# A mixture-of-experts layer on one core: the expert loop written out, and the order of work at its start changed

**Trace summary.** One profiled execution on the slowest core, in us unless ns is written; L12 is line 12 of the kernel. 1 busy time (PEld: TensorE's weight loads), 2 busy tenths in 40 slices (PEclk: granted clock), 3 DMA queues, 4 the chain that ended last, 5 costly groups with the idle time before them and its releaser, 6 DMA issues.

```text
span 985.7 us, 13198 instructions
## 1 busy us (share of the span) xinstructions
PE 924.8 (94%) x4354; PEld 677.6 (69%) x4354; DVE 802.4 (81%) x1257; ACT 656.9 (67%) x854; POOL 324.4 (33%) x190
## 2 busy tenths in 40 slices
PE   6999989889999999999999799999999999999991
PEld 2666865558655677777777577777777777777760
DVE  0459977657855899899989689999989999999868
ACT  2355255732214788888888588888878888888852
POOL 1217442000004243434344234434343434344320
PEclk9999999989999999999999899999999999999996
DMA  9431003431495799999999989999999999999954
GB/s 349 187 109 63 0 1 140 161 139 44 187 359 204 259 360 367 368 371 361 366 361 362 363 298 357 366 362 372 363 362 363 360 364 372 356 364 371 315 169 173
DMA packets 52456, 275.23 MB, mean 279 GB/s; under 512 B 10434, under 2 KB 11202, under 8 KB 26528
## 3 DMA queue, kind: packets, MB, share of 16 engines
q1 hardware_dynamic: 35280, 234.96, 61.5%
q0 software_dynamic: 15360, 37.50, 15.2%
q10 hardware_dynamic: 1744, 1.86, 0.6%
HBM read 257.77 MB, written 33.18 MB: 295 GB/s over the span
## 4 chain that ended last, share of the span: by engine, by line
PE 79%; DVE 11%; DMA 5%; issue 2%; ACT 2%; SPq 0%; ACTq 0%; POOLq 0%; DVEq 0%
PE bank L1529 71%; PE bank L1534 8%; DMA W<-in_w_e_up 3%; DVE sel L1139 2%; DVE top L1133 2%; DVE lg L1183 1%; DVE w_lo L1395 1%; DMA y_rows<-y,idx_u 1%; DMA rel<-in_rel_bias 1%; DVE lg L1180 1%; DVE sh_acc L1504 0%; ACT lg L837 0%; DVE yr L1509 0%; ACT w_hi L922 0%; DMA yr<-y_rows 0%
## 5 line engine op out<-in xcount | busy, mean ns | idle before, releaser
L1395 DVE TENSOR_TENSOR w_lo<-W,w_hi 128x2048 fp32r<-128x2048 f32 x104 | 238.2, 2293 | 53.8 <-ACT w_hi L922 52.1
L922 ACT ACTIVATE w_hi<-W 128x2048 fp32r<-128x2048 f32 x104 | 199.0, 1915 | 49.1 <-PE bank L1529 39.1
L661 POOL DMA_INDIRECT y_rows<-y,idx_u x63 | 102.6, 1629 | 358.2 <-ACT y L947 351.7
L1529 PE MATMUL bank<-w_hi,xgT_hi 128*96 128x512 f32 x512 | 208.1, 407 | 8.1 <-issue 6.5
L1529 PE MATMUL bank<-w_hi,xgT_lo 128*96 128x512 f32 x512 | 204.4, 399 | 0.0
L655 POOL DMA_INDIRECT xg<-x_rows,idx_u x64 | 153.0, 2391 | 42.2 <-DVE idx_u L1346 22.1
L1529 PE MATMUL bank<-w_lo,xgT_hi 128*96 128x512 f32 x416 | 164.3, 395 | 0.0
L1452 DVE TENSOR_TENSOR w_lo<-W,w_hi 128x2048 fp32r<-128x2048 f32 x63 | 144.4, 2292 | 1.2 <-ACT w_hi L981 0.5
L981 ACT ACTIVATE w_hi<-W 128x2048 fp32r<-128x2048 f32 x63 | 120.4, 1912 | 0.0
L1529 PEld LDWEIGHTS bank<-w_hi,xgT_hi 128*96 128x96 f32 x512 | 84.3, 165 | 41.8 <-issue 7.0
L1529 PEld LDWEIGHTS bank<-w_hi,xgT_lo 128*96 128x96 f32 x512 | 83.4, 163 | 36.7 <-issue 0.3
(11 more groups left out here) (241 smaller groups left out, 1479.5 us busy)
## 6 DMA issues: line engine op xcount, KB each, us to landing
W<-in_w_e_down SPq DMA_DIRECT2D x64, 1024.0 KB, 13.5
W<-in_w_e_gate SPq DMA_DIRECT2D x52, 1024.0 KB, 12.3
W<-in_w_e_up SPq DMA_DIRECT2D x52, 1024.0 KB, 18.3
fifth<-in_w_e_gate SPq DMA_DIRECT2D x12, 1024.0 KB, 12.5
fifth<-in_w_e_up SPq DMA_DIRECT2D x12, 1024.0 KB, 18.3
w_chan<-in_w_chan SPq DMA_DIRECT2D x4, 1024.0 KB, 26.5
w_out_sb<-in_w_out SPq DMA_DIRECT2D x2, 2048.0 KB, 9.0
yr<-y_rows SPq DMA_DIRECT2D x8, 512.0 KB, 5.3
```

Of the source, the lines that this page charges most:

```text
L661: pool.indirect_dma_start(out=y_dram[buf][:, :], out_offset=bass.IndirectOffsetOnAxis(ap=idx_u[0:CAP, ibuf:ibuf + 1], axis=0), in_=y[buf][ ...
L922: act.activation(gu_hi(n, j), half(Wgu[gu_slot(n)], j), ACT.Copy).then_inc(gu_his, 1)
L1395: dve.tensor_tensor(half(Wgu_lo[s], j), half(Wgu[s], j), gu_hi(n, j), ALU.subtract).then_inc(gu_los, 1)
L1529: return pe.matmul(dst, lhsT, rhs, start=start, stop=stop)
```

**Starting point.**

- median of 3 executions: 988.13 us (984.51 to 992.05)
- the profiled execution's own time: 987.51 us
- its span in the trace: 985.7 us
- PE (TensorE) busy: 924.8 us (94%)
- DVE (VectorE) busy: 802.4 us (81%)
- ACT (ScalarE) busy: 656.9 us (67%)
- POOL (GpSimd) busy: 324.4 us (33%)
- moved by DMA: 275.23 MB, mean 279 GB/s
- the chain that ended last: PE 79%, DVE 11%, DMA 5%

**Reference program.**

```python
def swiglu(h, wg, wu, wd):
    return (jax.nn.silu(h @ wg) * (h @ wu)) @ wd

# T=512 tokens, D=1024, E=64 experts, 8 chosen per token, d_expert=256, all float32
def moe_ffn(x, w_router, router_bias, w_e_gate, w_e_up, w_e_down, w_s_gate, w_s_up, w_s_down):
    xt = x.reshape(B * S, D)
    top_idx, top_w = route(xt, w_router, router_bias)
    routed = routed_experts(xt, top_idx, top_w, w_e_gate, w_e_up, w_e_down)
    shared = swiglu(xt, w_s_gate, w_s_up, w_s_down)
    return (routed + shared).reshape(B, S, D)
# for every token t: routed[t] = sum over its 8 experts e of top_w * swiglu(x[t], w_gate[e], w_up[e], w_down[e])
x = layer_norm(ALPHA * x + ffn, ln2_g, ln2_b)
```

**Patch.** All 64 experts are written out on each engine, so that every wait is on a constant and no engine turns back. GpSimd clears one gather buffer ahead of the first gather, not two, and each further one ahead of its own gather. TensorE transposes the first expert's rows ahead of the shared product of the last token block, and the wait for all of VectorE's shared sums moves behind the first expert's gate product; VectorE makes the last shared sum after the rows' rest. In the first expert alone, VectorE makes the slot comparison for expert 4 between the two rests of expert 1's weights instead of after h.

```diff
--- before.py
+++ after.py
@@ -38,8 +38,7 @@
 SLOTS = 4
 GU_SLOTS = 5
 AHEAD = 4
-UNROLL = 20
-TURNS = 2
+ROWS_KEPT = 20
 SKEW = 640
 ALPHA = 2.0 ** 0.25
 LN_EPS, RMS_EPS = 1e-5, 1e-6
...
@@ -403,9 +402,9 @@
 
         return (2, 3, 0, 1, 4)[n % GU_SLOTS]
 
-    def gu_count(turn, n):
-
-        return turn * (UNROLL // GU_SLOTS * 32) + (n // GU_SLOTS + 1) * 32
+    def gu_count(e):
+
+        return (e // GU_SLOTS + 1) * 32
 
     def gu_hi(n, j):
 
@@ -438,20 +437,10 @@
 
         return (e - (n % 2)) * 8
 
-    turn = [0]
-
     def run_experts(eng, step):
 
-        turn[0] = 0
-        for e in range(AHEAD):
-            step(e, e, first=e == 0)
-        with eng.Fori(0, TURNS) as i:
-            turn[0] = i
-            for n in range(AHEAD, AHEAD + UNROLL):
-                step(i * UNROLL + n, n)
-        turn[0] = TURNS
-        for e in range(AHEAD + TURNS * UNROLL, E):
-            step(e, e - TURNS * UNROLL, last=e == E - 1)
+        for e in range(E):
+            step(e, e, first=e == 0, last=e == E - 1)
 
     block = ctx.enter_context(nc.Block())
 
@@ -526,10 +515,7 @@
             sp.wait_ge(down_summed, (e + 1) * 2)
             load_d(e + SLOTS, (n + 2) % SLOTS, d_loaded[(n + 2) % SLOTS])
 
-        with sp.Fori(0, TURNS) as i:
-            for n in range(UNROLL):
-                load_next(i * UNROLL + n, n)
-        for e in range(TURNS * UNROLL, E - GU_SLOTS):
+        for e in range(E - GU_SLOTS):
             load_next(e, e)
         e = E - GU_SLOTS
         sp.wait_ge(down_summed, (e + 1) * 2)
@@ -641,9 +627,7 @@
         pool.iota(giota[:, :], [[1, G]], base=0, channel_multiplier=0, allow_small_or_imprecise_dtypes=True).then_inc(tables, 1)
 
         pool.wait_ge(v_filled, NO_V["gu", TB - 1] + 1)
-        for i in range(2):
-            pool.memset(xg[i][:, :], 0.0).then_inc(xg_clear, 1)
-        pool.wait_ge(xg_clear, 2)
+        pool.memset(xg[0][:, :], 0.0).then_inc(xg_clear, 1)
         pool.wait_ge(x1_stored, 16 * TB)
 
         last_token = pool.to_reg(T - 1)
@@ -668,21 +652,20 @@
             else:
                 pool.wait_ge(idx_made, (e - AHEAD + 1) * 2)
                 pool.wait_ge(xgT_summed, e * 2 - 6)
-            gather(n % 4, n % UNROLL, gathered[n % 4])
+            gather(n % 4, n % ROWS_KEPT, gathered[n % 4])
 
         def scatter_e(e, n, first=False):
             pool.wait_ge(y_made, 2 * e + 2)
             if not first:
 
                 pool.wait_ge(scattered[n % 2], y_free(e, n))
-            scatter(n % 2, n % UNROLL, scattered[n % 2])
+            scatter(n % 2, n % ROWS_KEPT, scattered[n % 2])
 
         pool.wait_ge(y_cleared, TB * 16)
         for e in range(AHEAD):
-            if e == 2:
-                for i in (2, 3):
-                    pool.memset(xg[i][:, :], 0.0).then_inc(xg_clear, 1)
-                pool.wait_ge(xg_clear, 4)
+            if e:
+                pool.memset(xg[e][:, :], 0.0).then_inc(xg_clear, 1)
+            pool.wait_ge(xg_clear, e + 1)
             gather_e(e, e)
 
 
...
@@ -954,7 +937,7 @@
 
         def round_gu(e, n):
 
-            act.wait_ge(gu_loaded[gu_slot(n)], gu_count(turn[0], n))
+            act.wait_ge(gu_loaded[gu_slot(n)], gu_count(e))
             if isinstance(e, int) and e < 3:
                 emptied_v(act, ("yd", TB - 1, 1))
             else:
...
@@ -1398,7 +1381,6 @@
         shared_add(1)
         gu_rest(0, 0, 1)
         shared_add(2)
-        shared_add(3)
 
 
         def indices(buf, done):
...
@@ -1437,6 +1419,8 @@
                 dve.tensor_tensor(Wd_lo[(n + 2) % SLOTS], Wd[(n + 2) % SLOTS], d_hi(n, True), ALU.subtract).then_inc(d_lo_v, 1)
             if not last:
                 gu_rest(e + 1, n + 1, 0)
+                if first:
+                    make_slots(e + AHEAD, n + AHEAD)
                 gu_rest(e + 1, n + 1, 1)
             dve.wait_ge(silu_made, e + 1)
             if not first:
@@ -1444,7 +1428,7 @@
             dve.tensor_tensor(h_sb[0:CAP, :], sg[0:CAP, :], bank[0][0:CAP, FE:2 * FE], ALU.mult).then_inc(h_made, 1)
             if not last:
                 transpose_x(e + 1, n + 1)
-            if not tail:
+            if not first and not tail:
                 make_slots(e + AHEAD, n + AHEAD)
             if not last:
                 dve.wait_ge(d_his, e + 1)
@@ -1457,13 +1441,14 @@
             if CAP < P:
                 dve.tensor_copy(part[:, :, CAP:P], zeros[:, 0:2 * (P - CAP)].rearrange("p (k c) -> p k c", k=2)).then_inc(hT_padded, 1)
         transpose_x(0, 0)
+        shared_add(3)
         run_experts(dve, expert)
 
         dve.engine_nop().then_inc(over["shift"], 1)
         for j in range(2):
             cols = slice(j * 512, (j + 1) * 512)
             dve.wait_ge(last_his, j + 1)
-            dve.scalar_tensor_tensor(y_last_lo[0:CAP, cols], bank[5 + j][0:CAP, :], slot_weight((E - 1) % UNROLL),
+            dve.scalar_tensor_tensor(y_last_lo[0:CAP, cols], bank[5 + j][0:CAP, :], slot_weight((E - 1) % ROWS_KEPT),
                                      y_last_hi[0:CAP, cols], ALU.mult, ALU.subtract).then_inc(last_los, 1)
         dve.wait_ge(acc_stored, 16 * TB)
         for b in range(TB):
@@ -1807,12 +1792,7 @@
         shared_turned(2)
         shared_turned(3)
         shared_down(2)
-        shared_down(3)
-
-
-
-        pe.wait_ge(s_emptied, len(FILLS_S))
-        pe.wait_ge(v_emptied, len(FILLS_V))
+
 
         def tokens(buf, done):
             cols = xg[buf][0:CAP, :].rearrange("p (c k) -> p k c", k=DK)
@@ -1876,11 +1856,15 @@
                 table_e(e + AHEAD, n + AHEAD, first=first)
 
             pe.wait_ge(h_made, e + 1)
-            if not first:
+            if first:
+                pe.wait_ge(v_emptied, len(FILLS_V))
+            else:
                 pe.wait_ge(hT_lo_made, e)
             transposes(bank[4], [h_cols[:, k, :] for k in range(2)]).then_inc(hT_summed, 1)
 
+        pe.wait_ge(s_emptied, len(FILLS_S))
         tokens_e(0, 0)
+        shared_down(3)
         run_experts(pe, expert)
         down_e(E - 1, SLOTS - 1, last=True)
         pe.wait_ge(picks_made, 2)
```

More of the change, by code:

```diff
@@ L238, in build @@
     y_last_lo = at("y_last_lo", 172, D, dt=F32R)
-    idx_u = at("idx_u", 181.75, UNROLL, dt=U32)
-    w_slot = at("w_slot", 182, UNROLL)
+    idx_u = at("idx_u", 181.75, ROWS_KEPT, dt=U32)
+    w_slot = at("w_slot", 182, ROWS_KEPT)
     tab = at("tab", 192.5, TB, E, COLS, dt=BF16)
@@ L947, in finish_y @@
                 act.activation(y[n % 2][0:CAP, j * 512:(j + 1) * 512], bank[5 + j][0:CAP, :], ACT.Copy,
-                               scale=slot_weight(n % UNROLL)).then_inc(y_made, 1)
+                               scale=slot_weight(n % ROWS_KEPT)).then_inc(y_made, 1)
         def transpose_x(e, n):
@@ L996, in _ @@
             act.wait_ge(down_summed, 2 * E - 1 + j)
-            act.activation(y_last_hi[0:CAP, cols], bank[5 + j][0:CAP, :], ACT.Copy, scale=slot_weight((E - 1) % UNROLL)).then_inc(last_his, 1)
+            act.activation(y_last_hi[0:CAP, cols], bank[5 + j][0:CAP, :], ACT.Copy, scale=slot_weight((E - 1) % ROWS_KEPT)).then_inc(last_his, 1)
         act.wait_ge(over["shift"], 1)
@@ L1423, in make_indices @@
             dve.wait_ge(idx_summed, e - (AHEAD - 1))
-            indices(n % UNROLL, idx_made)
+            indices(n % ROWS_KEPT, idx_made)
         def expert(e, n, first=False, last=False):
@@ L1431, in expert @@
             if last:
-                dve.tensor_copy(idx_f[0:CAP, :], idx_u[0:CAP, n % UNROLL:n % UNROLL + 1]).then_inc(picks_made, 1)
+                dve.tensor_copy(idx_f[0:CAP, :], idx_u[0:CAP, n % ROWS_KEPT:n % ROWS_KEPT + 1]).then_inc(picks_made, 1)
                 dve.wait_ge(tables, 8)
```

**After the run.** Change in run time: -0.87%.

| | before | after |
|---|---|---|
| median | 989.26 us (10 executions) | 980.08 us (976.20 to 985.13, 10 executions) |
| ratio, 95% interval | | 0.9913 (0.9896 to 0.9931) |
| the profiled execution's own time, its span | 987.51, 985.7 us | 976.20, 974.5 us |
| PE busy | 924.8 us | 908.2 us |
| DVE busy | 802.4 us | 796.4 us |

The change saves 8.6 us by the ratio (6.8 to 10.3), 9.2 us between the medians. The two traces differ by 11.2 us, but 4.6 us of that lie ahead of anything changed: the first expert weight load is issued at 259.86 us before and 255.23 us after, and other runs of this study scatter as widely at that point.

The account below looks back on a forecast made before the run. TensorE and the weight transfers were taken to bound the expert stage at nearly the same pace, with the transfer on the end. 988.1 us less 3.5 (start) and 4 (back edge) gave 980.6, rounded to 980 us, range 971 to 986.

Parts of the forecast that it names:

- The back edge: Between the loop's two turns: TensorE's 6.49 us idle and the DMA share's fall to about 0.6 cost some 4 us of transfers.
- TensorE's quicker pace: Loop's 40 experts written out: TensorE could gain some 12 us more, but this turns into waits for weights.
- The start: First experts: earlier transposes and a moved slot comparison start expert 1 some 3.5 us sooner, all counted in the end time.
- Where the waits come: In the last experts, TensorE's quicker pace was to turn into waits for weights.
- The two limits side by side: Expert stage: TensorE at about 9.9 us an expert, transfers at 10.0 us; the transfer lies on the end.
- More stalls, or more bandwidth: Written-out experts: two or three fetch stalls end near 1000 us (slower by over 1%: 0.03); 2% more DMA gives 970 us.

**Why the prediction was right, and which of its steps were off.**

The forecast was 980 us and the time 980.08 us. The main cause is as forecast: the change makes TensorE's way through the experts quicker by far more than the time shows, and the weight loads give back only the few microseconds in which they had stood idle: about 5.3 us with the loop written out, lost before around its back edge, and about 2.2 us with the new order at the start. With half of each down weight load left out in both kernels ("light loads" below), the change gains 26.7 us (985.87 to 959.19); with the full loads 9.2 us (989.26 to 980.08). The loads cover some 17.5 us of it.

That the forecast hit to a tenth is luck. Its sum, 3.5 us for the start and 4 us for the back edge, was taken from 988.1 us, where ten executions have a median of 989.26, and then rounded down by 0.6 us; and the first term was some 1.3 us too large, the second some 1.3 us too small, by the ratios measured for each part alone.

- **The back edge.** It was said that the idle 6.49 us of TensorE between the two turns of the loop, and the drop in transfers behind it, cost some 4 us. Writing out alone, with the old order at the start, gained 5.3 us (3.1 to 7.6), so the term holds within its interval. That kernel has TensorE's quicker pace too, but its transfers moved 1.93 MB more than the kernel before between 545 and 585 us (14.79 against 12.86), 5.2 us at its 370 GB/s, and nearly balance elsewhere; the gain lies there. In the looped kernels the stall is there in every trace taken (6.4 to 6.5 us); in no written-out one do TensorE, ScalarE or VectorE have a wait without a releaser among the experts. The Trainium skill, in "Runtime: NRT & Kernel Launch", section "Instruction fetch mechanics", says that a taken branch to code outside the fetched window has to fetch it before the engine can go on. The stall at the one place where the engines branch back agrees, and from 553 to 575 us the DMA queues for instructions moved 8 packets in the kernel before and 2 in the kernel after; that the fetch makes the stall is not shown by that.
- **The start.** It was said that 3.5 us come off and all reach the end. TensorE's gain was larger, 4.7 us, and its worth smaller by the measured ratio: the new order alone gained 2.2 us (0.6 to 3.8, which does not exclude 3.5), and in its trace the last long load lands 2.5 us sooner. The missing step was to follow the loads instead of TensorE. Of expert 4's three loads only the down load moved (3.9 us sooner); its gate and up loads wait for the stored shared sums, which did not come sooner.
- **TensorE's quicker pace.** It was sized at some 12 us over 40 experts and said to be worth nothing. The size was a little low: with light loads the way from the second expert on fell by 23.4 us, of which 6.4 are the stall, about 1.3 the slow products behind it (six of them 0.42 to 0.54 us apart instead of 0.23, at a granted clock of 0.50, the 1.2 GHz level, after the idle time) and 0.7 a slower product of the second expert (8.02 against 7.35 us); some 15 us are left. Most of that is at one place: from an expert's slot table to the next expert's first product TensorE took about 0.72 us in the loop and 0.38 us written out, 13.6 us over 40 experts. That it is worth nothing with full loads agrees with the bytes above; the pace alone was not run.
- **Where the waits come.** They were placed in the last experts. They begin already near 500 us: from there TensorE loses 1 to 3 us in every 50, and ScalarE stands 33.8 us in all for up loads that land 31 us after their issue. TensorE's 469 matmuls between 800 and 890 us became 436.
- **The two limits side by side.** It was said that TensorE and the transfers bind the kernel before at nearly the same pace, 9.9 and 10.0 us an expert, and that the transfer lies on the end. The sizes were about right: with a sixth of the weight bytes taken away the kernel before got only 2.8 us faster (0.8 to 4.6), and from the second expert on the changed kernel needs 10.0 us an expert with full loads (619.8 us for 62 experts) and 9.7 with light ones (598.7 us). But inside the loop TensorE's own pace bound it, and from 345 to 920 us ScalarE waited there for a weight load once, 0.4 us; the loads came to bind only through the faster code.
- **More stalls, or more bandwidth.** The way to a slower kernel, stalls of straight code waiting for its instructions, did not come: TensorE, ScalarE and VectorE have no wait without a releaser in the written-out experts. GpSimd has three in the changed kernel, of 5.5 to 7.8 us, in place of its usual wait for the down product's rows, and off the chain. Nor did the DMA give 2% more: the changed kernel moved 363 GB/s from 345 to 545 us and 367 from 585 to 890, the kernel before 365 and 363.

**What to carry to other kernels.**

When two engines finish side by side, quicken one and the other's idle time is the most that you gain: size a saving by what the co-limit regains, and follow each saving into the issue times of the loads, one load at a time. To learn which of the two binds, take bytes away from the loads with the instructions unchanged, in the kernel before and after; that separates them at once. The back edge of a loop with a large body cost 6.5 us of TensorE here; write such a loop out, but expect more than the stall back only where the loads have room.

**What the runs showed of the hardware.**

- A DMA share near 1 is no sign of full transfers. With half of each down weight load left out it stood at 0.96 to 1.01, outside the back edge, while 310 to 335 GB/s were moved and no engine waited for a load; with full loads in the kernels before and after at 1.02 to 1.03 with 360 to 372 GB/s. What told the two apart is the time from issue to landing of an up load: 11 us without a wait, 18 us in the kernel before, 31 us where ScalarE waited. The Trainium skill, in "Perfetto Trace Analysis", section "Identifying the Most-Contended Engine", says to judge DMA by HBM utilization, the bytes moved against the memory's peak, and not by occupancy, since 16 DMA engines make that misleading. The runs with the lighter loads agree, with a share of 0.96 at 310 GB/s.
- TensorE's stream ran slower inside the loop of two turns, where the waits' counts come from the loop's register, than written out: 251 against 262 matmuls in 50 us, with half of each down load left out in both. The large products are 0.23 us apart in both; the loss is between the slot table and the next expert's first product, 0.72 against 0.38 us. Which of the loop's instructions there costs it was not separated.
